# The spacing of the a tiles in SBUF: 1152 bytes a tile in place of 1088

## The diff under test

The tiles of a_hi and a_lo get 16 more numbers that nothing reads or writes. A tile is 1152 bytes, and 1152 is 128 modulo 256, where 1088 is 64. The gap between the two buffers shrinks from 112 numbers to 48. Both buffers grow by 512 bytes and the gap loses 256, so that all that lies behind a_lo starts 768 bytes later. Slices of a tile are as before (columns 0 to 272, or 16 to 272).

```diff
         y = sb("y", [P, KD, T])
-        a_hi = sb("a_hi", [P, KD, T], F32R)
-        sb("a_gap", [P, 112])
-        a_lo = sb("a_lo", [P, KD, T], F32R)
+        a_hi = sb("a_hi", [P, KD, T + 16], F32R)
+        sb("a_gap", [P, 48])
+        a_lo = sb("a_lo", [P, KD, T + 16], F32R)
         sb("b_gap", [P, 16])
```

## The computation

```python
def conv_ffn(x, w_up, conv_w, conv_b, w_down):
    h = x @ w_up
    ...
    return ((u * jax.nn.gelu(g)) @ w_down).astype(x.dtype)

def swiglu(x, wg, wu, wd):
    return (jax.nn.silu(x @ wg) * (x @ wu)) @ wd
```

## Where the time went without the edit

| | |
|---|---|
| median of three runs | 1753.13 us |
| the profiled execution's own time | 1753.2 us |
| its span, first to last instruction | 1751.4 us |
| PE (matmuls) busy | 1738.0 us, 99% of the span, 14102 instructions |
| DVE busy | 1143.0 us, 65% |
| ACT busy | 954.3 us, 54% |
| DMA | 297.75 MB, mean 170 GB/s |
| matmuls of `three` on the a buffers | 2080 by each of its three lines: 1472 with 256 columns, 608 with 272 |

### Its profile

The page is one execution under the profiler, slowest core; times in us unless marked ns, Lnnn a source line. Parts: engine busy times, 40 slices in busy tenths (PEclk is TensorE's granted clock), DMA queues, the critical chain, the costliest instruction groups (busy, mean ns, idle before and its releaser), DMA issues.

```text
span 1751.4 us, 32873 instructions
## 1 busy us (share of the span) xinstructions
PE 1738.0 (99%) x14102; PEld 1705.5 (97%) x14102; DVE 1143.0 (65%) x1842; ACT 954.3 (54%) x1521; POOL 123.0 (7%) x130
## 2 busy tenths in 40 slices
PE   9999999999999999999999999999999999999998
PEld 8989999997899999999999999999999999999998
DVE  7776998575689875855547765554656546775544
ACT  7665776466467664744434454444454444764443
POOL 1002000110020002000011020001000002020003
PEclk9999999999999999999999999999999999999999
DMA  6434555554445555455554545555455555245552
GB/s 233 139 104 164 177 187 187 189 173 161 141 163 194 191 186 187 168 171 180 173 177 156 169 156 179 172 180 169 157 174 168 192 183 167 97 170 191 186 188 97
DMA packets 85057, 297.75 MB, mean 170 GB/s; under 512 B 10512, under 2 KB 13456, under 8 KB 84912
## 3 DMA queue, kind: packets, MB, share of 16 engines
q1 hardware_dynamic: 84176, 294.85, 49.9%
q10 hardware_dynamic: 736, 0.80, 0.1%
HBM read 294.57 MB, written 1.05 MB: 169 GB/s over the span
## 4 chain that ended last, share of the span: by engine, by line
PE 92%; DVE 3%; POOL 2%; ACT 1%; DMA 1%; issue 0%; SPq 0%; DVEq 0%; POOLq 0%
PE ps L1495 24%; PE ps L1494 23%; PE ps L1496 23%; PE ps L1500 11%; PE ps L1546 2%; POOL acc L906 2%; PE ps L1541 2%; PE ps L1542 2%; DVE w_lo L933 1%; PE ps L1567 1%; PE ps L1828 1%; DMA raw<-stream 1%; DVE y L988 1%; PE ps L1510 0%; ACT w_hi L446 0%
## 5 line engine op out<-in xcount | busy, mean ns | idle before, releaser
L933 DVE TENSOR_TENSOR w_lo<-raw,w_hi 128x1024 fp32r<-128x1024 f32 x557 | 691.5, 1249 | 331.0 <-ACT w_hi L446 212.5
L446 ACT ACTIVATE w_hi<-raw 128x1024 fp32r<-128x1024 f32 x557 | 580.2, 1050 | 171.7 <-DMA raw<-stream 149.7
L1494 PE MATMUL ps<-a_hi,w_hi 128*128 128x256 f32 (+1 forms) x2080 | 589.0, 283 | 0.6 <-DVE w_lo L933 0.5
L1495 PE MATMUL ps<-a_lo,w_hi 128*128 128x256 f32 (+1 forms) x2080 | 587.2, 282 | 0.0
L1496 PE MATMUL ps<-a_hi,w_lo 128*128 128x256 f32 (+1 forms) x2080 | 583.8, 281 | 0.0
L1494 PEld LDWEIGHTS ps<-a_hi,w_hi 128*128 128x128 f32 x2080 | 391.0, 188 | 1.6 <-DVE w_lo L933 1.0
L1496 PEld LDWEIGHTS ps<-a_hi,w_lo 128*128 128x128 f32 x2080 | 392.1, 189 | 0.0
L1495 PEld LDWEIGHTS ps<-a_lo,w_hi 128*128 128x128 f32 x2080 | 390.6, 188 | 0.5
L1494 PE MATMUL ps<-h_hi,w_hi 128*128 128x256 f32 (+1 forms) x800 | 228.7, 286 | 0.2 <-DVE y L949 0.2
L1495 PE MATMUL ps<-h_lo,w_hi 128*128 128x256 f32 (+1 forms) x800 | 227.3, 284 | 0.0
L1496 PE MATMUL ps<-h_hi,w_lo 128*128 128x256 f32 (+1 forms) x800 | 226.8, 283 | 0.0
(11 more groups left out here) (281 smaller groups left out, 2364.7 us busy)
## 6 DMA issues: line engine op xcount, KB each, us to landing
raw<-stream SPq DMA_DIRECT2D x557, 512.0 KB, 3.3
x<-xT SPq DMA_DIRECT2D x2, 512.0 KB, 4.9
out<-x SPq DMA_DIRECT2D x8, 128.0 KB, 1.8
work<-pT ACTq DMA_DIRECT2D x2, 256.0 KB, 3.2
par<-params SPq DMA_DIRECT2D x1, 283.5 KB, 12.0
tmp<-causal ACTq DMA_DIRECT2D x1, 208.0 KB, 2.5
con<-consts SPq DMA_DIRECT2D x1, 194.5 KB, 9.8
tmp<-pos SPq DMA_DIRECT2D x1, 128.0 KB, 9.8
```

The costliest lines, as they stand in the source:

```text
L446: nc.scalar.activation(w_hi[:, u % SLOTS, :], raw[:, u % SLOTS, :], ACT.Copy).then_inc(w_hi_ready, 1)
L933: nc.vector.tensor_tensor(w_lo[:, u % SLOTS, :], raw[:, u % SLOTS, :], w_hi[:, u % SLOTS, :].bitcast(F32), ALU.subtract).then_inc(w_lo_rea ...
L1494: nc.tensor.matmul(dst, wh, xh, start=first, stop=False, skip_group_check=True)
L1495: nc.tensor.matmul(dst, wh, xl, start=False, stop=False, skip_group_check=True)
```

## A guess before measuring

PE's own start-to-start matmul pace was taken as the bound. 3.5 ns more on each of 1472 narrow tiles, 5.15 us, and 0 for all else, on 1753.2 less 0.07 for the median, gave 1758.3 us; range 1751 to 1763.

## Timing with the edit

About level: a run takes 0.45% more time than it did.

Three runs of the changed kernel gave 1760.39, 1760.91 and 1761.57 us, a median of 1760.91 against 1753.13: 1.0045 times the time before, 95% interval 1.0031 to 1.0059. The change makes the kernel slower by 7.8 us. The profiled execution is the one of 1760.91 us (span 1759.1, and 1.8 around it), so span and time grew together.

A forecast was written before the change was run, and what follows sets the result against it.

The forecast's parts named there:

- the steps: 256-column a reads: start-to-start address distances modulo 256 become -64, +64, 128; 3.5 ns more a tile, 5.15 us over 1472 tiles.
- The 768 bytes at nothing: Buffers behind a_lo move by three times 256 bytes, so b, h and the rest keep their pace: 0.
- The writes at nothing: 72 ACT and 72 DVE writes into the a tiles: taken as 0, at most 0.9 us either way.
- 272 columns at nothing: The 608 wide a tiles: taken as 0, with bounds of -0.9 to +2.1 us.
- L1495 unchanged at 118.2: 256-column matmul of a tile, still entered by -64 and left by +64: stays at 118.2 ns.
- One price for a step: 256 columns: each start-to-start distance modulo 256 has its own cost, +64 being the cheap one; bound 4.7 ns more a tile.
- The pairs and the opening: down0's paired reads and up4's first reads, with other address distances, at 117.6 and 117.9 ns a matmul; used to price the change.
- Period two: In up0 of the changed trace, tile times should alternate, repeating every second tile.
- (a): Rival: start address sets the price, or loss is a fixed average; 1753 us; 0.31 together with its other form.
- its other form: Rival: 272 columns gain 3.0 us while 256 columns lose 5.15; 1755.3 us; within the shared 0.31.
- (b): Rival, faster: reads starting half of 256 apart interfere least, L1494 below about 113 ns; 1745 to 1748 us; chance 0.12.
- The formula without an address: Skill page's warm matmul distance, columns over 2.4 plus 2.5 ns: 109.2 for 256 columns, making the change worth 0; not followed.

## Looking back

### Why the prediction was right, point by point

- **What bounds the kernel: right.** PE's distance from start to start is the time; the stages' own losses, 7.7 us, are the whole growth of the span.
- **The sign and the range: right; the size was too small,** 7.8 us where the steps summed to 5.15.
- **The 768 bytes at nothing: right,** shown by itself (0.9999). **The writes at nothing: right as far as seen:** a loss of the kind needs only the read order (1.0018 with the layout of before), and the stages account for all of the time.
- **272 columns at nothing: right** for the change, 0.02 us in up3, but by luck. The three lines changed from 126.2, 123.3 and 125.5 ns to 124.7, 126.7 and 123.6, so that L1495, entered by -64, went from the cheapest to the dearest, and only the sum stayed. It was no insensitivity either: other addresses gave 2978 and 3013 a unit against 3000.
- **L1495 unchanged at 118.2: the term that was mis-sized.** By the starts of up0 the three lines of a tile now take 117.3, 122.1 and 117.3 ns. L1494 and L1496 cost a little less than the 117.8 forecast; L1495, entered and left by the same steps as before, takes 3.9 more than was put down. That makes 356.7 a tile against the forecast 353.8. In up5 the lines take 117.0, 118.3 and 118.0, 353.3 in all: the forecast fits this level and not the other.
- **One price for a step: wrong.** The starts of the earlier trace rows already spoke against it: in the kernel before, L1494, always entered by +64 and left by -64, takes 116, 112, 117 and 119 ns with a_hi at 192, 0, 64 and 128. These are as far apart as the steps' prices and further. With the steps kept and the a buffers moved by 64 bytes the units went from 2853 to 2827; with a cheaper mix of steps by the theory they stayed at 2853; with the step of 128 nearly gone they rose to 2860. The pairs and the opening, on which the prices rested, differ from whole units in more than their steps. That 353.8 came out near one of the two levels was partly luck.
- **Period two: right in up5 only.** In up0 the intervals have a period of four tiles, though the places repeat after two: the L1495 intervals go 127.3, 122.6, 116.0, 122.7. So an interval depends on more than the step just made.
- **The rivals.** (a) fell for the narrow columns, since up0 is not at 116.8, and in its other form too, since up3 gained nothing. (b) fell: L1494 takes 117.0 or more on average, not under 113. The formula without an address, from the Trainium skill, TensorE: Matmul & The Clock Gate, Back-to-back issue gap, is there the gap of an isolated matmul, not of a stream with a weight load ahead of each matmul. Its estimate of 109.2 ns is further from the trace than before: the same matmuls in other layouts and orders took 2800 to 2860 ns a unit with 256 columns (116.7 to 119.2 ns each) and 2978 to 3013 with 272.

### What to carry to other kernels

When PE hardly ever waits, read the distance between its starts, unit by unit and stage by stage; the busy share and the duration of one matmul don't show a loss of 2%. Buffer spacing modulo 256 against the weight tiles can cost or give back such a loss without any instruction changing, and the order in which a unit reads its tiles is a free way to try another sequence: one run of it, with the paces of all stages compared, says more than prices carried over from stages that read in another order. Profile the same program twice before a difference of one such level is put down to an edit.

### What was not expected of the hardware

- Units of 24 matmuls on the a buffers hold levels to a few ns: 2800, 2827, 2853 or 2860 ns with 256 columns, 2978, 2987, 3000 or 3013 with 272. At the granted 2.4 GHz the first three are 840, 848 and 856 cycles a tile, steps of eight. A stage keeps its level from its first units to its last, unless other matmuls come between.
- At one set of addresses two levels can each keep themselves going: the same program had up5 at 2827 in one profile and at 2853 in another, and the same code of up0 was at 2827 and at 2853 in two kernels. In the spread of the runs this is 1.1 us, one stage.
- The cost of a moving tile turns with the place of the weights. That PE's two reads, moving tile and weight tile, get in each other's way is the reading that fits this; the records show no stall that names it. What picks the level, and why the levels have these values, stays open. Other engines' reads and writes as a part of it were not tried by themselves.
